# Gate products moved ahead of the decay preparation and two places forward in the recurrence

### What does this kernel compute?

```python
def _rwkv7_branch(p, gate, mu, w0, w2, a0, a2, k_k, k_a, r_k, lnx_g, lnx_b):
    ...
    p = p + mu * (p_prev - p)
    r, k, v, wl, al = jnp.split(p, (W, 2 * W, 3 * W, 3 * W + RWKV_LORA), axis=-1)
    w_log = -jax.nn.softplus(-(w0 + jnp.tanh(wl) @ w2)) - 0.5
    decay = jnp.exp(-jnp.exp(w_log.astype(jnp.float32)))
    a = jax.nn.sigmoid(a0 + al @ a2)
    ...
    kk = heads(k * k_k)
    kk = kk / jnp.maximum(jnp.linalg.norm(kk, axis=-1, keepdims=True), 1e-12)
    k = k * (1.0 + (a - 1.0) * k_a)
    ...
    def step(state, inp):
        r_t, w_t, k_t, v_t, a_t, b_t = inp
        sa = jnp.einsum('bhvk,bhk->bhv', state, a_t)
        state = (state * w_t[:, :, None, :] + sa[..., None] * b_t[:, :, None, :]
                 + v_t[..., None] * k_t[:, :, None, :])
        return state, jnp.einsum('bhvk,bhk->bhv', state, r_t)
...
def first_block(x, mem, positions, w_in, b_gate, ...):
    ...
    for l in range(DEPTH):
        h = x @ w_in[l]
        ...
        branches = jnp.stack([y_rwkv, y_mla, y_conv, y_mem], axis=2)
        proj = jnp.einsum('bsnc,ncd->bsnd', branches, w_o_branch[l])
        gates = jax.nn.sigmoid(merge.reshape(B, S, N_BRANCH, D) + b_gate[l])
        merged = jnp.sum(gates * proj, axis=2)
        out = merged @ w_out[l]
        x = _layer_norm(DEEPNORM_ALPHA * x + out, ln_g[l], ln_b[l])
    return x
```

### What does the change do?

On PE, the products of unit 2 (`gate(2, 0)`, `gate(2, 1)`), and the small products `mod_columns(8)` ahead of them, now stand before the decay products and not behind them. `gate(4, 0)` now stands behind `branch(3)`, before the transposes. From there on each place between the steps of the recurrence gets the panel that stood two places later. ACT's program follows the same order. On DVE, `merge(4)` moves from the end of the powers of the first block to right behind the masks of that block, where `merge(5)` stands in the second. The amount of work is the same.

```diff
@@ -498,6 +498,9 @@
 
                 mod_columns(7)
                 mod_rows(8)
+                mod_columns(8)
+                gate(2, 0)
+                gate(2, 1)
 
                 pe.wait_ge(s["tanh_in"], l + 1)
                 pe.wait_ge(s["vec_in"], 32 * (l + 1))
@@ -507,19 +510,17 @@
                         last = mm(A(2 * half + k // 2)[:, (k % 2) * T:(k % 2 + 1) * T],
                                   lora[rows, k * P:(k + 1) * P], rhs, start=True, stop=True)
                 last.then_inc(s["wa_ps"], 1)
-                mod_columns(8)
-                gate(2, 0)
                 pe.wait_ge(s["o_done"], 4 * l + 4)
                 pe.wait_ge(s["ksq_in"], l + 1)
                 for k in range(KW):
                     last = mm(A(4 + k // 2)[:, (k % 2) * T:(k % 2 + 1) * T], c("head_ones"), rsq[:, k, :],
                               start=True, stop=True)
                 last.then_inc(s["knorm_ps"], 1)
-                gate(2, 1)
                 branch(2)
                 gate(3, 0)
                 gate(3, 1)
                 branch(3)
+                gate(4, 0)
 
                 pe.wait_ge(s["rwkv_f"], l + 1)
                 for n, src in enumerate((Bf, Kf, pm[:, M_V:M_V + 4, :])):
@@ -570,12 +571,15 @@
                             last = mm(A(b + 2)[:, par * P:(par + 1) * P], AR[:, g, i, par, :],
                                       Bf[:, g, i * P:(i + 1) * P], start=True, stop=True)
                         last.then_inc(s["prod_ps"], 1)
-                        if g == 1:
-                            gate(4 + i, i)
+                        if g == 1 and i == 0:
+                            gate(4, 1)
+                        elif g == 1:
+                            branch(5)
                         elif g == 3 and i == 0:
-                            gate(4, 1)
+                            pe.wait_ge(s["conv_done"], l + 1)
+                            branch(4)
                         elif g == 3:
-                            branch(5)
+                            gate(6, 0)
                     pe.wait_ge(s["prod_in"], k * 4 + 4)
 
 
@@ -619,11 +623,7 @@
                             last = mm(A(3 * q)[:, (h % 4) * P:(h % 4 + 1) * P], U[:, h, :],
                                       X[:, i, h, :, :].rearrange("p s c -> p (s c)"), start=True, stop=True)
                         last.then_inc(pow_ps[q], 1)
-                    if i == 0:
-                        pe.wait_ge(s["conv_done"], l + 1)
-                        branch(4)
-                    else:
-                        gate(6, 0)
+                    gate(5 + i, i)
                     pe.wait_ge(pow_act[0], k * act_n[0] + 6)
                     pe.wait_ge(pow_dve[1], k * dve_n[1] + 9)
 
@@ -650,7 +650,10 @@
                         at = slice(h * 64, (h + 1) * 64)
                         mm(A(3)[:, at], QkT[:, h, :], Vtm[:, i, at], start=h == 0, stop=False, skip_group_check=True)
                         mm(A(3)[:, at], QbT[:, h, :], UV[:, at], start=False, stop=False, skip_group_check=True)
-                    gate(5 + i, i)
+                    if i == 0:
+                        gate(5, 1)
+                    else:
+                        branch(6)
                     pe.wait_ge(s["mt_in"], k + 1)
                     for ch in range(2):
                         n1 = 2 * i + ch
@@ -668,7 +671,6 @@
                             last = mm(A(3)[rows, h * 64:(h + 1) * 64], AR[:, h // 2, i, 2 + h % 2, rows], S[:, n1 % 2, h // 2, :],
                                       start=False, stop=True, skip_group_check=True)
                     last.then_inc(s["y_ps"], 1)
-                branch(6)
                 gate(7, 0)
                 pe.wait_ge(s["yn_in"], l + 1)
                 for i in range(NT):
@@ -832,27 +834,28 @@
                         mod_columns(2 + 2 * a)
                         mod_rows(3 + 2 * a)
 
+                mod_columns(7)
+                mod_rows(8)
+                mod_columns(8)
+                gate(2, 0)
                 act.wait_ge(s["mixed"], l + 1)
                 a_(rsq[0:64, 0, :], pm[0:64, M_L, :], ACT.Tanh).then_inc(s["tanh_in"], 1)
-                mod_columns(7)
-                mod_rows(8)
+                gate(2, 1)
                 act.wait_ge(s["wa_ps"], l + 1)
                 for k in range(KW):
                     a_(sw[:, k, :], A(k // 2)[:, (k % 2) * T:(k % 2 + 1) * T], ACT.Sigmoid, bias=v("w0", k))
                 for k in range(KW):
                     last = a_(sa[:, k, :], A(2 + k // 2)[:, (k % 2) * T:(k % 2 + 1) * T], ACT.Sigmoid, bias=v("a0", k))
                 last.then_inc(s["wa_in"], 1)
-                mod_columns(8)
                 act.wait_ge(s["kk_in"], l + 1)
                 a_(rsq, kk, ACT.Square).then_inc(s["ksq_in"], 1)
-                gate(2, 0)
                 act.wait_ge(s["knorm_ps"], l + 1)
                 for j in range(2):
                     last = a_(rsq[:, 2 * j:2 * j + 2, :], A(4 + j).rearrange("p (u t) -> p u t", t=T), ACT.Sqrt)
                 last.then_inc(s["knorm_in"], 1)
-                gate(2, 1)
                 gate(3, 0)
                 gate(3, 1)
+                gate(4, 0)
                 for n, dst in enumerate((Btm, Ktm, Vtm)):
                     act.wait_ge(s["tm_ps"], 4 * l + n + 1)
                     for i in range(NT):
@@ -869,13 +872,13 @@
                 for i in range(NT):
                     k = 2 * l + i
                     if i:
-                        gate(5, 1)
+                        gate(6, 0)
+                    else:
+                        gate(4, 1)
                     hs = [slice(4 * q, 4 * q + 4) for q in range(2)]
                     for q in range(2):
                         act.wait_ge(pow_ps[q], k * 9 + 1)
                         a_(NT2[:, hs[q], :], four(A(3 * q + 1)), ACT.Copy).then_inc(pow_act[q], 1)
-                    if i == 0:
-                        gate(4, 0)
                     act.wait_ge(s["rv_ps"], k + 1)
                     a_(X[:, i, :, 1, :], A(5).rearrange("p (h c) -> p h c", c=64), ACT.Copy).then_inc(s["rv_in"], 1)
                     for q in range(2):
@@ -885,17 +888,15 @@
                     for q in range(2):
                         act.wait_ge(pow_ps[q], k * 9 + 3)
                         a_(N2[:, hs[q], :], four(A(3 * q)), ACT.Copy).then_inc(pow_act[q], 1)
-                    if i == 0:
-                        gate(4, 1)
                     for level in range(2):
                         for q in range(2):
                             act.wait_ge(pow_ps[q], k * 9 + 5 + 2 * level)
                             a_(Tr[:, hs[q], :], four(A(3 * q)), ACT.Copy).then_inc(pow_act[q], 1)
                     act.wait_ge(pow_ps[0], k * 9 + 9)
                     a_(UX[:, :, 0:4, :], A(0).rearrange("p (h s c) -> p s h c", h=4, s=2), ACT.Copy).then_inc(pow_act[0], 1)
-                    if i:
-                        gate(6, 0)
                     gate(5 + i, i)
+                    if i == 0:
+                        gate(5, 1)
                     act.wait_ge(s["y_ps"], k + 1)
                     a_(Y[:, i, :], A(3), ACT.Copy).then_inc(s["y_in"], 1)
                 act.wait_ge(s["ystd_req"], 2 * l + 1)
@@ -1203,8 +1204,7 @@
                         masked(0, 3, A(b + 2)[:, 0:256].rearrange("p (m h t) -> p m h t", m=1, h=2), ("diag16", "off16", "off32"))
                         dve.drain()
                         V.tensor_tensor(U[:, hs, :], NTD[:, hs, :], over_heads(ident, 2), ALU.add).then_inc(s["prod_in"], 1)
-                    if i:
-                        merge(5)
+                    merge(4 + i)
                     k = 2 * l + i
                     hs = [slice(4 * q, 4 * q + 4) for q in range(2)]
 
@@ -1227,8 +1227,6 @@
                         add_u(6 + 2 * level)
                     dve.wait_ge(pow_ps[1], k * 9 + 9)
                     V.tensor_copy(UX[:, :, 4:8, :], A(3).rearrange("p (h s c) -> p s h c", h=4, s=2)).then_inc(pow_dve[1], 1)
-                    if i == 0:
-                        merge(4)
                     dve.wait_ge(s["mt_ps"], k + 1)
                     for ch in range(2 if i == 0 else 1):
                         last = V.tensor_tensor(MT[:, ch, :, :], four(A(1 + ch)), over_heads(c("head_ones"), 4), ALU.mult)
```

### What did one profiled run look like?

How to read it: one execution, slowest core, us unless ns; L and a number is a source line. 1 busy time by engine, 2 the same in 40 slices (tenths; PEclk the granted TensorE clock), 3 DMA queues, 4 the chain that set the end, 5 groups by cost and what they waited for, 6 DMA issues and landing times.

```text
span 3351.5 us, 41308 instructions
## 1 busy us (share of the span) xinstructions
PE 2945.7 (88%) x16084; PEld 2428.6 (72%) x16084; DVE 1217.4 (36%) x1750; ACT 707.4 (21%) x1327; POOL 1031.4 (31%) x483
## 2 busy tenths in 40 slices
PE   8978799999787996899979886999969999688797
PEld 7955689689456883688767665887858878576695
DVE  4943733167446423200241363001340013424327
ACT  3433112044331110111121242111120111213211
POOL 0000000000000000466554403665626656361585
PEclk9988899999888998999989998999979999799899
DMA  6558212455672123222221202222212222130353
GB/s 220 187 223 317 77 62 76 153 180 200 237 267 76 51 101 123 92 94 94 88 88 53 74 1 69 88 100 88 88 51 93 95 88 100 51 113 23 106 174 124
DMA packets 67455, 383.82 MB, mean 115 GB/s; under 512 B 19072, under 2 KB 20736, under 8 KB 21888
## 3 DMA queue, kind: packets, MB, share of 16 engines
q1 hardware_dynamic: 66464, 379.19, 31.9%
q10 hardware_dynamic: 864, 2.84, 0.2%
HBM read 380.96 MB, written 1.05 MB: 114 GB/s over the span
## 4 chain that ended last, share of the span: by engine, by line
issue 32%; POOL 10%; POOLq 9%; PE 5%; DMA 2%; SPq 1%; DVE 1%; ACT 1%; DVEq 0%; ACTq 0%
POOL m_ws L1578 9%; POOLq L1577 7%; PE m_bank L1667 2%; DMA m_ring<-in_panels 2%; SPq L1531 1%; POOL m_ws L1596 1%; POOLq L1590 1%; POOLq L1595 1%; PE m_bank L1810 0%; PE m_bank L1622 0%; PE m_bank L1623 0%; PE m_bank L1624 0%; PE m_bank L1788 0%; PE m_bank L1775 0%; PE m_bank L1740 0%
## 5 line engine op out<-in xcount | busy, mean ns | idle before, releaser
L1622 PE MATMUL m_bank<-m_aT,m_ws 128*128 128x512 f32 (+1 forms) x1664 | 607.3, 365 | 52.6 <-DVE m_aT_low L2009 37.7
L1623 PE MATMUL m_bank<-m_aT_low,m_ws 128*128 128x512 f32 (+1 forms) x1664 | 604.4, 363 | 0.0
L1624 PE MATMUL m_bank<-m_aT,m_ws 128*128 128x512 f32 (+1 forms) x1664 | 604.2, 363 | 0.0
L1578 POOL TENSOR_TENSOR m_ws<-m_ring,m_ws 128x2048 fp32r<-128x2048 f32 x127 | 595.4, 4688 | 18.7
L1667 PE MATMUL m_bank<-m_ws,m_hs 128*128 128x512 f32 x1848 | 439.2, 400 | 38.6 <-DVE m_hs L2055 28.3
L1667 PEld LDWEIGHTS m_bank<-m_ws,m_hs 128*128 128x128 f32 x1848 | 356.7, 194 | 120.9 <-issue 39.3
L1572 POOL MEMSET m_small<- 128x1 f32 x1 | 0.1, 99 | 1326.0 <-POOLq L161 1326.0
L1622 PEld LDWEIGHTS m_bank<-m_aT,m_ws 128*128 128x128 f32 x1664 | 318.2, 191 | 104.8 <-issue 34.5
L1624 PEld LDWEIGHTS m_bank<-m_aT,m_ws 128*128 128x128 f32 x1664 | 317.8, 191 | 48.3
L1623 PEld LDWEIGHTS m_bank<-m_aT_low,m_ws 128*128 128x128 f32 x1664 | 318.1, 191 | 47.6
L2046 DVE TENSOR_TENSOR m_hidT<-m_sg,m_bank 128x512 f32 (+1 forms) x88 | 54.7, 621 | 771.5 <-ACT m_sg L1885 771.5
(11 more groups left out here) (348 smaller groups left out, 3923.2 us busy)
## 6 DMA issues: line engine op xcount, KB each, us to landing
m_ring<-in_panels SPq DMA_DIRECT2D x352, 1024.0 KB, 4.9
m_bias<-in_rpb SPq DMA_DIRECT2D x48, 64.0 KB, 2.3
m_hT<-in_ln_rows ACTq DMA_DIRECT2D x2, 1024.0 KB, 6.4
m_con<-in_con SPq DMA_DIRECT2D x1, 1408.0 KB, 12.9
m_memT<-in_memT SPq DMA_DIRECT2D x1, 1024.0 KB, 5.7
x_tok<-in_x SPq DMA_DIRECT2D x1, 1024.0 KB, 14.1
m_ctx_tok<-in_ctx SPq DMA_DIRECT2D x1, 1024.0 KB, 5.0
out<-x_tok SPq DMA_DIRECT2D x1, 1024.0 KB, 4.0
```

The source lines that it names most:

```text
L1578: nc.gpsimd.tensor_tensor(ws[:, p, 1, :], ring[:, p, :], ws[:, p, 0, :].bitcast(F32), ALU.subtract)\
L1622: mm(out, w, a, start=start, stop=False)
L1623: mm(out, w, a_low, start=False, stop=False)
L1624: return mm(out, w_low, a, start=False, stop=stop)
```

### How fast was the old version?

| what | value |
|---|---|
| time, median of 3 | 3352.54 us (3350.64 to 3356.04) |
| the profiled execution | 3354.28 us |
| its span in the profile | 3351.5 us |
| mean granted clock of PE (1 is full) | 0.942 |
| PE busy | 2945.7 us (88%) |
| DVE busy | 1217.4 us (36%) |
| ACT busy | 707.4 us (21%) |
| first gate product, last gate product starts | 332.5 us, 1272.4 us |
| PE idle before gate products until a merge on DVE (line 978) | 40.4 us in 8 waits |

### What was expected?

PE was taken as dense where the change acts, except for its wait for DVE before gate(3, 0). 10 + 2 + 4 + 3 = 19 us a layer, less 1, made 36 us over two layers: 3388 us, range 3368 to 3402.

### Did it help?

The kernel now needs 1.5% more time.

The changed kernel takes 3402.29 us (median of 4 runs, 3401.78 to 3403.91) where the kernel before takes 3352.34 us: a ratio of 1.0148, 95% interval 1.0131 to 1.0166, or 50 us more. The profiled run took 3401.78 us with a span of 3398.7 us, 47.2 us over the span before. All of that lies in the first model: the second, which is unchanged, took 2012.7 us in the profile before and 2012.5 us in the one after.

A forecast was written before the change was run, and what follows sets the result against it.

The forecast's parts named there:

- the decay products delay DVE's chain, and the norm is ready by then: Before gate(3, 0): decay products end near 345, sigmoids reach DVE at 348 to 352, norm chain starts at 355 to 359.
- I take 10 us later: In each layer, the end of PE's wait before gate(3, 0), until DVE reaches merge(2), moves out by 10 us.
- the three holes: New PE waits per layer: about 2 us at gate(4, 0), 4 us at gate(6, 0), some 3 us more at gate(7, 0).
- less 1: Taken off the 19 us a layer: 1 us for a later gate on PE that finds its bank free.
- moved panels cost nothing in sum, and merge(4) behind the masks is hidden: In the recurrence, panels moved forward add 0 us in sum; merge(4) hides behind products, as merge(5) did.
- The way to the other side: Gates start at 317 at full rate, DVE's chain 4 us earlier, new holes covered: 3345 us; faster by over 0.2%, chance 0.05.

### Why was the prediction right on the direction and short by over a quarter on the size?

The forecast was 3388 us, with a range of 3368 to 3402 and a chance of 0.89 for slower. The time is 3402.29 us: slower, and 0.3 us above the top of the range. Forecast were 36 us more; 50 us were measured.

**Main cause.** The change makes two separate losses, both on PE and both waits for DVE. In the traces the second, unchanged model starts 47.4 us later; the first loss is 21.1 us of that and the second 25.9 us. First, two gate panels (15.8 us) were put in front of the decay products, from whose sigmoids DVE's longest chain starts. The matmul engine has to wait for the end of that chain in any case, so `gate(3, 0)` started later, by 7.9 us in layer 1 and 13.2 us in layer 2, counted from the last attention products. Second, panels moved up to places where their PSUM bank isn't free yet, for the merge on DVE that frees it comes later: 12.8 us in layer 1 and 13.1 us in layer 2. Each loss was found alone. With the gates put first and nothing else moved, the second model started 24.4 us later than in the kernel before (time 3386.45 us, ratio 1.0081, 95% interval 1.0049 to 1.0113). With the gates put back and the other panels left moved, it started 21.4 us later (3381.14 us, ratio 1.0067, 1.0044 to 1.0090). Together these are 45.8 of the 47.4 us, but so closely only by luck: in the trace with the gates put back the second loss is 27.8 us over both layers, and the decay stage 7.4 us shorter than before, for its decay products ran at full rate in layer 1 too (2.96 us, where the kernel before took 5.65).

**Right: the decay products delay DVE's chain, and the norm is ready by then.** The prediction put the gates at about 325, the sigmoids at 348 to 352 and the start of the norm chain at 355 to 359 us in layer 1. Measured were 327.16, 348.91 and 355.65, and DVE no longer waited for the norm.

**Right in the sum by luck: "I take 10 us later", for each layer.** Counted from the last attention products it was 7.9 us in layer 1 and 13.2 in layer 2, and only their sum, 21.1 us, is near the 20 that were forecast. (The norm chain itself started 9.9 us later in layer 1, but 1.95 us of that stand ahead of these products, where the work is the same.) The step that was wrong is to read one layer as typical. In the kernel before, PE was granted half its rate (1.2 GHz) from 322.9 to 338 us in layer 1, so the decay products took 5.65 us there and 2.96 us in layer 2, and the stretch from the last attention products to `gate(3, 0)` took 63.88 and 58.33 us. In the three traces with the decay products first (the kernel before, the changed kernel with them put back, and the kernel with only the first block's panels moved), this stretch was 56.1 to 58.8 us in five of the six layers; in the three with the gates first (the changed kernel, the kernel before with these gates alone moved, and the changed kernel with merge(5) moved) it was 71.5 to 74.5 us in all six. So, with the slow layer left out, the price of this order is at least 12.7 us a layer and some 14 us between the means.

**Right: where the three holes are, and how long.** About 2, 4 and 3 us were forecast for `gate(4, 0)`, `gate(6, 0)` and `gate(7, 0)`; 2.26, 3.75 and 4.09 − 0.78 = 3.31 us were measured. That the hole at `gate(6, 0)` is a wait for the bank was shown by moving the merge that frees it, merge(5), in between the masks: the wait vanished, and nothing grew in the powers behind it (34.5 us from `gate(6, 0)` to the next gate, where the changed kernel took 36.2 with a panel that was 1.7 us longer). For the other two holes it is read from the trace, where each ends with a merge on DVE; no run took them away.

**Mis-sized, and the reason why the forecast fell short: what a hole costs after it has ended.** For the holes the sum had 2 + 4 + 3 less 1, 8 us a layer and 16 in both; measured were 12.76 and 13.14, 25.9 us. That is 9.9 us of the 11 us by which the 36 us forecast fall short of the 47.0 us that the two stretches grew; the medians differ by 3 us more than that. The sum took the waits alone. The "less 1", for a later gate that finds its bank free, did not come: the two waits of 0.78 us behind `gate(7, 0)` stand as they did. And the panels behind the two longer holes took 8.75 and 8.86 us and not 7.07 and 7.17, 1.7 us more each, 3.4 us a layer. With 9.3 us of holes this makes 12.7 us, the 12.76 us by which the stretch from `gate(3, 0)` to the output projection grew in layer 1. Windows of the changed kernel, layer 1 (start:end and length, the busy us of PE, PEld, DVE, ACT and POOL with their instructions, then the granted clock of PE, DMA share and GB/s):

```profile
517.90:522.00 4.10, 0.39 (x4) 0.20 (x2) 3.95 (x8) 0.00 (x0) 0.00 (x0) 0.98 0.08 34
522.00:525.50 3.50, 3.46 (x9) 2.81 (x10) 1.81 (x2) 0.00 (x0) 0.00 (x0) 0.53 0.00 0
525.50:527.00 1.50, 1.50 (x9) 1.32 (x8) 0.00 (x0) 0.00 (x0) 0.00 (x0) 1.00 0.00 0
...
582.40:586.40 4.00, 0.00 (x0) 0.00 (x0) 3.23 (x5) 1.16 (x2) 0.00 (x0) 1.00 0.30 125
586.45:590.00 3.55, 3.55 (x9) 2.84 (x10) 2.99 (x3) 2.03 (x3) 0.00 (x0) 0.54 0.02 5
```

In both cases the granted clock is still full while PE stands idle (0.98 and 1.00), and falls to half about as work begins again. The Trainium skill, page "TensorE: Matmul & The Clock Gate", section "Part 1: The HAM clock gate (the "warmup" mystery)", says that the matmul engine falls to the lower of two clocks, 1.2 GHz, when it has been idle, and comes back to 2.4 GHz with activity; the trace agrees, with 0.53 and 0.54 behind the holes and 0.97 to 1.00 after that. With merge(5) moved, `gate(6, 0)`, now without a hole, ran its 7.07 us.

**Right: moved panels cost nothing in sum, and merge(4) behind the masks is hidden.** With only the first block's panels moved, the stretch from `gate(3, 0)` to the output projection grew by 3.2 and 3.6 us in the two layers. In layer 1 holes of 2.17 and 0.78 us make 2.95 of it, in layer 2 two holes of 0.78 us and panels that ran 1.7 us slower make 3.2. The kernel took 3358.67 us (ratio 1.0014, 0.9998 to 1.0031).

**The way to the other side** needed the gates to start as early as 317 us. In the changed kernel they start at 327.16: their start waited on the mod panels before them, whose last wait for the DMA ended at 323.06.

About 2.5 us of the difference between the two profiles stand ahead of the last attention products of the two layers, where the work is the same, and 2.2 us are won back between the last output projection and the second model; no run here tells what they are.

### What carries over to other kernels?

Where an engine has a hole because it waits for another engine's chain, work may go into the hole, but not in front of the product that starts the chain: put the product first, and the filler behind it. A filler helps only where its own buffer is free at that moment, so read for each new place when the bank's last reader ends, and not only whether there is time; and read such prices from every layer or iteration of the trace, for one of them may have run at another clock.

### What did the runs show of the hardware that was not expected?

A hole of about 4 us on PE cost 1.7 us more than its length in the changed kernel, since the panel behind it began at half the granted clock; a hole of 2.26 us cost nothing beyond itself (7.17 us for the panel behind it, the clock at 1.00). In between it is open: the 2.80 us hole before the output projection of the kernel before cost nothing in layer 1, where the products behind it took 27.73 us, and 1.7 us in layer 2, where they took 29.43. Windows of the changed kernel, layer 1, around `gate(4, 0)`:

```profile
408.20:410.40 2.20, 0.00 (x0) 0.00 (x0) 1.99 (x6) 0.00 (x0) 0.00 (x0) 1.00 0.49 78
410.40:417.40 7.00, 6.95 (x32) 6.14 (x33) 0.59 (x1) 0.00 (x0) 0.00 (x0) 1.00 0.30 125
```

The price isn't fixed. Behind holes of 3.74 to 4.09 us the panel took 8.75 and 8.86 us in layer 1 of the changed kernel, 10.00 and 9.60 us in that layer with the decay products put first again, and 10.04 us at `gate(7, 0)` with merge(5) moved: 1.7 to 2.9 us more than without a hole. In the dearer cases the clock had begun to fall within the hole and was back later. With merge(5) moved, the windows of the hole at `gate(7, 0)` and of the start of the panel are:

```profile
579.50:583.50 4.00, 0.00 (x0) 0.00 (x0) 3.19 (x5) 1.13 (x2) 0.00 (x0) 0.89 0.29 119
583.60:588.00 4.40, 4.40 (x10) 3.49 (x11) 3.66 (x7) 2.86 (x4) 0.00 (x0) 0.50 0.01 4
```

A longer hole was not dearer. Behind the 17.8 to 24.7 us before `gate(3, 0)` the two panels took 15.5 to 17.1 us in the six traces, 1.4 to 3.1 us over two at full rate (14.08 us at the end of the same layer).
